# Delta rule: the sums of squares of queries and keys as one product, with the halves of the partitions added on VectorE

## The chip, the cores and the metric

The kernel runs on one core of a Trainium2 chip. The metric is the device time of one launch in microseconds, as the median of several runs. A profiled execution of the same program gives the trace from which the rows below come. TensorE is called PE (its weight loads PEld), VectorE is DVE, ScalarE is ACT and GpSimd is POOL, as in the profile.

## The reference, cut to what matters

Two transformer blocks over a sequence of 512 tokens of width 2048, in float32. The first block has a chunked gated delta rule with 8 heads of width 128; its queries and keys are normalised per token:

```
def l2norm(x):
    xf = x.astype(jnp.float32)
    return xf * lax.rsqrt(jnp.sum(xf * xf, axis=-1, keepdims=True) + EPS)
...
        qkv = causal_conv_silu(jnp.concatenate([d_q, d_k, d_v], axis=-1), conv_w[l])
        q, k, v = jnp.split(qkv, 3, axis=-1)
...
        q = l2norm(to_heads(q)) * DN_HEAD_DIM ** -0.5
        k = l2norm(to_heads(k))
```

The sum runs over the 128 channels of one head. In the kernel a head's queries lie as 128 partitions (channels) by 512 columns (tokens), so the sum is over partitions.

## The kernel before

Every projection is a `gemm` of one unit: 128 output channels by 512 tokens, summed over 16 tiles (`KT`) of the 2048 inputs. For accuracy each float32 operand is split in a high part (rounded to fp32r) and a low part, and each of the 16 tiles takes three products of 128x512: high times high, high times low, low times high. So a unit is 48 products. ACT makes the high part of a unit's weights (`hi`, L463), DVE the low part (`lo`, L925), each in four quarters, one or two units ahead; the SyncE queue loads the weights. Every engine has its own instruction list, written out by hand, and engines wait for each other on counting semaphores. What stands behind a waiting instruction on its engine waits too. Every product is recorded at L1619, so products are told apart by their tiles: `gemm<-act_hi,w_hi` and the like are the projections, `pb<-scratch` the small products of the delta rule, `pb<-parts,sums` the sums of squares.

A head of the delta rule has four units: queries (j = 0), keys (j = 1), gate, values. The function `beside` lays head h's four units (`part(j, k0, k1)`) as filler between the small dependent products of head h - 1: the inversion of a triangular matrix by seven levels (`level_u`, `level_w` on PE, `level` on DVE and ACT, a mask on POOL) and then the recurrence over four chunks. Heads 1 to 7 are turns of a hardware loop; head 0 stands before it, written out. Its `beside` is not there yet, so its units only have their own work around them. A last `beside`, without sums of squares, works off head 7.

For each of queries and keys the chain is this. PE ends the unit; DVE scales it (L1127), does the convolution (L1133, L1135) and a clamp (L1136); ACT makes the sigmoid (L470 to L472); DVE works off a level of the head before, takes two low weight quarters, then multiplies (L1144, `SS`, semaphore `dn_s`); ACT squares twice, once into the high part `NSH` and once in full into `SQ` (L476, L477, `dn_sq`), while DVE takes two more low quarters; DVE subtracts (L1147) to get the low part `NSL` (`dn_sl`); PE multiplies both parts with a matrix of minus ones into one bank (`norm_sum`, `dn_ss`); ACT takes the reciprocal root (L482, L483, `dn_r`); DVE scales the queries or keys with it (L1160, L1161) and goes to the next unit. Behind L1147 on DVE stands the next level: L1285, L1286, L1288 and L1290. Behind the squares of the queries on ACT stand four scalings of the values (L670). In `beside`, PE comes to `norm_sum` after tile 14 of the unit that follows, and in head 0 after tile 15.

The second block already sums the squares of its own queries and keys in one product: ACT squares the lower 64 partitions and the upper 64 into two tiles of 64 partitions (L866, L867), and DVE adds them in three instructions of 64 partitions (L1512 to L1514).

Of the kernel before, what the change touches and what calls it, by code (L numbers as in the profile page):

```python
# [12 lines left out]
P = 128  # L13
S = 512
D = 2048
KT = D // P
# [42 lines left out]
F32 = mybir.dt.float32  # L59
F32R = mybir.dt.float32r  # L60
ACT = mybir.ActivationFunctionType
ALU = mybir.AluOpType
# [25 lines left out]
def build(nc, w, w_ab, xT, memT, rows_in, consts, negatives, params, ws_t, bs_b, ln_rows, rel, x1_dram, rows_dram, way_v, way_w, outT):  # L88
    with ExitStack() as ctx:
        def sb(name, shape, dt=F32):  # L90
            return ctx.enter_context(nc.sbuf_tensor(name, shape, dt))
# [18 lines left out]
        parts = sb("parts", [P, 5 * S], F32R)  # L110
        sums = sb("sums", [P, 2 * P], F32R)
# [10 lines left out]
        pb = [ctx.enter_context(nc.psum_tensor(f"pb{i}", [P, S], F32)) for i in range(6)]  # L122

        def tl(i, n=1):
            return scratch[:, i * S:(i + n) * S]

        C = {n: cst[:, i * P:(i + 1) * P] for i, n in enumerate(CONSTS)}
        Y, E, SS, SQ = tl(0), tl(1), tl(2), tl(3)
# [14 lines left out]
        ML, VN, ST, OSQ, OR = tl(9, 2), tl(12)[:, 0:P], tl(12)[:, 2 * P:3 * P], tl(13), tl(13)  # L143
        ZN = tl(14)
        VD = tl(12)[:, P:2 * P]
        NSH, NSL, OSH, OSL = (parts[:, i * S:(i + 1) * S] for i in range(4))
        QA, KA, VA, SGA = (tl(i) for i in (4, 5, 6, 8))
        LB, SPB, WB = (scratch[:, i * S:i * S + NB * (NB + 1) // 2 * P] for i in (9, 12, 15))
        n = NB * (NB + 1) // 2 * P
# [47 lines left out]
        def pair(a, two):  # L197

            return a.rearrange("p (r two t) -> p r two t", two=2, t=P)[:, :, two, :]

        def turned(a):

            return pair(a, 1)[:, :, ::-1]
# [24 lines left out]
        H = P // 2  # L228
# [26 lines left out]
        sem = {n: ctx.enter_context(nc.semaphore(n)) for n in names}  # L255
# [197 lines left out]
        def _(act):  # L453
            st = Steps(act, sem["act_steps"])
            A = nc.scalar.activation
# [11 lines left out]
            def sigmoid(ready, n, done):  # L467

                act.wait_ge(sem[ready], n)
                st.then(A(E, SS, ACT.Exp, scale=-1.0))  # L470
                st.then(A(E, E, ACT.Ln, bias=1.0))
                A(E, E, ACT.Exp, scale=-1.0).then_inc(sem[done], 1)  # L472

            def squares(hi_part, whole, src, done):

                A(hi_part, src, ACT.Square)  # L476
                A(whole, src, ACT.Square).then_inc(sem[done], 1)  # L477

            def rsqrt(dst, src, scale, ready, n, done):

                act.wait_ge(sem[ready], n)
                st.then(A(dst, src, ACT.Ln, bias=eps[:, 0:1], scale=scale))  # L482
                A(dst, dst, ACT.Exp, scale=-0.5).then_inc(sem[done], 1)  # L483
# [169 lines left out]
            def level(h, k):  # L653
                if k == LEVELS - 1:
                    act.wait_ge(sem["y_ps"], h + 1)
                    A(YI, pb[4][:, :], ACT.Copy)
                act.wait_ge(sem["u_ps"], (LEVELS - 1) * h + k)
                if k < LEVELS - 1:
                    A(UI[:, 0:P], pb[2][:, 0:P], ACT.Copy).then_inc(sem["u_sb"], 1)  # L659
                else:  # L660
                    A(UI[:, 0:P], pb[2][:, 0:P], ACT.Copy, scale=bits(C_ODD, k))
                    A(UI[:, P:2 * P], pb[2][:, 0:P], ACT.Copy, scale=bits(C_EVEN, k)).then_inc(sem["u_sb"], 1)
# [16 lines left out]
            def scaled_values(h):  # L679
                act.wait_ge(sem["dv_in"], 64 * h + 64)  # L680
                scaled(h, lambda c: by_row(VB, NB)[:, c], VB, "beta")
# [6 lines left out]
            def dn_hi(h, j):  # L688
                hi(4 * h + (U_DN + j + 2), (U_DN + j) % 2)

            def q_or_k(h, j, p=None):
                if p is not None:
                    level(p, 3 + 2 * j)
                dn_hi(h, j)
                sigmoid("dn_y", 4 * h + j + 1, "dn_sig")
                if p is not None:
                    level(p, 4 + 2 * j)
                act.wait_ge(sem["dn_s"], 2 * h + j + 1)
                squares(NSH, SQ, SS, "dn_sq")
                if j == 0 and p is not None:  # L700
                    scaled_values(p)
                rsqrt(E, pb[0][:, :], -1.0, "dn_ss", 2 * h + j + 1, "dn_r")
# [31 lines left out]
            v_sig(3)  # L734
            v_var(3)
            q_or_k(0, 0)
            q_or_k(0, 1)
            z_of_head(0)
            v_of_head(0)
# [176 lines left out]
        def _(dve):  # L916
            st = Steps(dve, sem["dve_steps"])
            V = nc.vector
# [198 lines left out]
            def dn_lo(h, j, quarters=range(4)):  # L1117
                lo(4 * h + (U_DN + j + 2), (U_DN + j) % 2, quarters)

            def conv(h, j, tensor):  # L1120

                u0 = U_DN + j
                u = 4 * h + u0
                unit(u)
                if j or not isinstance(h, int):
                    dve.wait_ge(sem["dn_n"], 3 * h + tensor)
                V.tensor_tensor(SS, bank[u0 % 2][:, :], XR, ALU.mult).then_inc(sem["evac"], 1)  # L1127
                dve.wait_ge(sem["evac"], u + 1)

                def tap(k):  # L1130
                    return par[:, bass.ds(12 * h + (C_CONV + 4 * tensor + k), 1)]

                st.then(V.tensor_scalar(Y, SS, tap(3), None, ALU.mult))  # L1133
                for k in (2, 1, 0):
                    st.then(V.scalar_tensor_tensor(Y[:, 3 - k:], SS[:, :S - 3 + k], tap(k), Y[:, 3 - k:], ALU.mult, ALU.add))  # L1135
                V.tensor_scalar(SS, Y, SILU_FLOOR, None, ALU.max).then_inc(sem["dn_y"], 1)  # L1136

            def q_or_k(h, j, p=None, mid=None):
                conv(h, j, j)
                if p is not None:  # L1140
                    level(p, 3 + 2 * j)
                dn_lo(h, j, (0, 1))
                dve.wait_ge(sem["dn_sig"], 4 * h + j + 1)
                V.tensor_tensor(SS, Y, E, ALU.mult).then_inc(sem["dn_s"], 1)  # L1144
                dn_lo(h, j, (2, 3))
                dve.wait_ge(sem["dn_sq"], 2 * h + j + 1)
                V.tensor_tensor(NSL, SQ, NSH.bitcast(F32), ALU.subtract).then_inc(sem["dn_sl"], 1)  # L1147
                if p is not None:
                    level(p, 4 + 2 * j)
                    if j == 1:  # L1150
                        keys_of_state(p)
                if j == 1:
                    decay(h, p is None)
                if mid:
                    mid()
                dve.wait_ge(sem["dn_r"], 2 * h + j + 1)
                if j == 0 and p is not None:
                    dve.wait_ge(sem["qg"], h)
                scale = SCALE if j == 0 else 1.0
                V.scalar_tensor_tensor(pair([QT, KTT][j], 0), pair(SS, 0), scale, pair(E, 0), ALU.mult, ALU.mult)  # L1160
                V.scalar_tensor_tensor(pair([QT, KTT][j], 1), turned(SS), scale, turned(E), ALU.mult, ALU.mult)\  # L1161
                    .then_inc(sem["dn_n"], 1)
# [96 lines left out]
            def decay(h, first):  # L1259

                dve.wait_ge(sem["rows_in"], 32 * h + 32)
                if not first:
                    dve.wait_ge(sem["ai"], h)
                for c in range(NB):
                    ins = V.tensor_scalar(blk(DEC, c), blk(GROW, c),
                                          gate["gc"][:, bass.ds(h + DN * c, 1)], 0.0, ALU.subtract, ALU.min)
                ins.then_inc(sem["dec_in"], 1)

            def keys_of_state(h):
                V.tensor_tensor(KGT, KB, EG, ALU.mult).then_inc(sem["kbg"], 1)  # L1270
# [65 lines left out]
            z_of_head(0)  # L1336
            v_of_head(0)
            with dve.Fori(1, DN) as h:
                st.enter(h - 1, 3 * 4 + 2 + 2 + 8)
                q_or_k(h, 0, h - 1)  # L1340
                q_or_k(h, 1, h - 1)
                z_of_head(h, h - 1)
                v_of_head(h, h - 1)
                st.leave(DN - 1)
# [272 lines left out]
        def _(pe):  # L1617
            def mm(out, a, b, start=True, stop=True, skip=False):
                return nc.tensor.matmul(out, a, b, start=start, stop=stop, skip_group_check=skip)  # L1619
# [148 lines left out]

            def norm_sum(h, j):
                pe.wait_ge(sem["dn_sl"], 2 * h + j + 1)  # L1770
                mm(pb[0][:, :], sums[:, P:2 * P], NSH, True, False)
                mm(pb[0][:, :], sums[:, P:2 * P], NSL, False, True).then_inc(sem["dn_ss"], 1)

            def dn_gemm(h, j, k0, k1):
                gemm(4 * h + (U_DN + j), (U_DN + j) % 2, k0, k1)
# [8 lines left out]
                    ins = mm(pb[2 + g][:, c * P:(c + 1) * P], blk(VTOK, c * GM + g), blk(wsT[:, :], g))  # L1784
                ins.then_inc(sem["sp_o"], 1)
            for j in range(2):
                dn_gemm(0, j + 1, 0 if j else 6, 15)
                norm_sum(0, j)
                dn_gemm(0, j + 1, 15, KT)

            def products(h):

# [114 lines left out]
                    at = 15  # L1907
                part(3, at, KT)

            dn_gemm(0, 3, 0, 8)  # L1910
            products(0)
            dn_gemm(0, 3, 8, KT)
            with pe.Fori(1, DN) as h:
# [191 lines left out]
```

## Time and profile before

| | us |
|---|---|
| median of 3 runs (lowest, highest) | 1892.02 (1891.56, 1894.4) |
| the profiled execution: its own time | 1891.41 |
| the profiled execution: its span, first to last instruction | 1889.9 |
| PE busy in the span | 1874.8 |
| DVE busy | 1202.9 |
| ACT busy | 838.4 |

The span is what the trace covers; the execution's own time is 1.5 us more. Busy time is the union of an engine's instructions in the span. PE is busy 99% of it, so the kernel's time is PE's work plus the few stretches in which PE waits. Products overlap: one is recorded for about 0.39 us, but the next starts about 0.23 us after it.

### The profile page before, as it was taken

The numbers are of one execution on the slowest core, as the hardware profiler recorded it, in microseconds if no ns is written. First come the engines' busy times: TensorE is split into PE (matmuls) and PEld (weight loads), VectorE is DVE, ScalarE is ACT, GpSimd is POOL, SyncE is SP. The second block draws the span as 40 slices with busy tenths as digits, with TensorE's granted clock in tenths as the row PEclk, the third lists the DMA queues.
The fourth block names the chain that finished last, engine by engine and source line by source line (L and its number), as shares of the span: only waits on it lengthen the run. The fifth ranks groups of instructions, "written<-read, shape, count | busy, mean of one in ns | idle before, by whom it ended". The sixth has DMA issues, their size and how long they took to land.

```text
span 1889.9 us, 26855 instructions
## 1 busy us (share of the span) xinstructions
PE 1874.8 (99%) x8848; PEld 1556.6 (82%) x8848; DVE 1202.9 (64%) x2246; ACT 838.4 (44%) x1645; POOL 112.1 (6%) x172
## 2 busy tenths in 40 slices
PE   9999999999999999999999999999999999999999
PEld 7788888888888888888888888888888888888887
DVE  6564687788777865734467575757575757576333
ACT  5653455454454544523344343434343434344111
POOL 0100011101111010001000000000000000000100
PEclk9999999999999999999999999999999999999999
DMA  8722333233332322344333434343434343433441
GB/s 329 288 100 72 84 111 101 100 89 100 100 98 102 90 88 101 121 146 144 141 121 110 153 113 149 111 148 110 146 114 141 118 138 122 136 119 130 147 153 67
DMA packets 67666, 238.64 MB, mean 126 GB/s; under 512 B 8352, under 2 KB 32544, under 8 KB 47136
## 3 DMA queue, kind: packets, MB, share of 16 engines
q1 hardware_dynamic: 57744, 202.40, 30.9%
q0 software_dynamic: 9728, 35.49, 6.8%
q8 instruction: 29, 0.48, 0.1%
q14 instruction: 21, 0.17, 0.0%
q10 hardware_dynamic: 144, 0.10, 0.0%
HBM read 211.32 MB, written 26.64 MB: 126 GB/s over the span
## 4 chain that ended last, share of the span: by engine, by line
PE 87%; DVE 8%; issue 2%; DMA 2%; ACT 1%; DVEq 0%; SPq 0%; POOL 0%; ACTq 0%
PE gemm L1619 75%; PE pb L1619 12%; DVE scratch L1135 1%; DVE w_lo L925 1%; DMA scratch<-in_w_ab 1%; DVE act_lo L934 1%; PE pb L1622 0%; DVE scratch L1127 0%; DMA raw<-in_w 0%; DMA way_w<-scratch 0%; DVE scratch L1133 0%; DVE scratch L1286 0%; ACT w_hi L463 0%; DVE scratch L1285 0%; DVE turn_t L1223 0%
## 5 line engine op out<-in xcount | busy, mean ns | idle before, releaser
L1619 PE MATMUL gemm<-act_hi,w_hi 128*128 128x512 f32 x2304 | 918.0, 398 | 0.2 <-DVE act_lo L934 0.2
L1619 PE MATMUL gemm<-act_lo,w_hi 128*128 128x512 f32 x2320 | 902.9, 389 | 1.6 <-DVE w_lo L925 1.6
L1619 PE MATMUL gemm<-act_hi,w_lo 128*128 128x512 f32 x2304 | 899.3, 390 | 0.0
L1619 PEld LDWEIGHTS gemm<-act_hi,w_lo 128*128 128x128 f32 x2304 | 432.4, 188 | 93.1
L1619 PEld LDWEIGHTS gemm<-act_lo,w_hi 128*128 128x128 f32 x2320 | 436.5, 188 | 85.9 <-ACT w_hi L463 1.9
L463 ACT ACTIVATE w_hi<-raw 128x512 fp32r<-128x512 f32 x616 | 337.1, 619 | 378.5 <-PE gemm L1619 357.3
L1619 PEld LDWEIGHTS gemm<-act_hi,w_hi 128*128 128x128 f32 x2304 | 433.3, 188 | 83.2 <-issue 0.8
L925 DVE TENSOR_TENSOR w_lo<-raw,w_hi 128x512 fp32r<-128x512 f32 x624 | 398.7, 694 | 152.2 <-ACT w_hi L463 146.0
L1619 PEld LDWEIGHTS pb<-scratch 128*128 128x128 f32 x932 | 135.4, 192 | 33.5 <-issue 8.1
L1619 PE MATMUL pb<-scratch 128*128 128x128 f32 (+3 forms) x932 | 141.9, 279 | 7.2 <-DVE scratch L1288 5.1
L1474 DVE SCALAR_TENSOR_TENSOR scratch<-gemm,scratch 128x512 f32<-128x512 f32 x24 | 16.6, 691 | 93.6 <-PE gemm L1619 93.6
L403 POOL TENSOR_TENSOR scratch<-scratch,cst 128x256 f32<-128x256 f32 x56 | 47.4, 852 | 416.3 <-DVE scratch L1199 242.1
L470 ACT ACTIVATE scratch<-scratch 128x512 f32<-128x512 f32 x56 | 35.2, 628 | 80.3 <-DVE scratch L1136 46.9
L1135 DVE SCALAR_TENSOR_TENSOR scratch<-scratch,par 128x511 f32<-128x511 f32 (+2 forms) x72 | 54.0, 750 | 9.7 <-DVE scratch L1133 2.5
L797 ACT ACTIVATE scratch<-big 128x512 f32 (+1 forms) x16 | 10.1, 632 | 108.7 <-DVE big L1388 108.7
L482 ACT ACTIVATE scratch<-pb,eps 128x512 f32<-128x512 f32 x41 | 28.1, 685 | 60.9 <-PE pb L1619 60.9
L1388 DVE TENSOR_TENSOR big<-gemm,scratch 128x512 f32 (+1 forms) x16 | 11.0, 687 | 69.2 <-PE gemm L1619 69.2
L659 ACT ACTIVATE scratch<-pb 128x128 f32<-128x128 f32 x40 | 11.0, 276 | 77.9 <-PE pb L1619 77.9
L1446 DVE TENSOR_TENSOR w_lo_t<-scratch,w_hi_t 128x640 fp32r<-128x640 f32 x30 | 23.4, 821 | 31.4 <-ACT w_hi_t L833 31.4
L436 POOL DMA_DIRECT2D scratch<-in_rel x7 | 3.8, 538 | 637.1 <-DVE scratch L1537 637.1
L833 ACT ACTIVATE w_hi_t<-scratch 128x640 fp32r<-128x640 f32 x30 | 20.5, 731 | 47.0 <-DMA scratch<-way_w 47.0
L472 ACT ACTIVATE scratch<-scratch 128x512 f32<-128x512 f32 x56 | 35.4, 632 | 1.8
(301 smaller groups left out, 1662.5 us busy)
## 6 DMA issues: line engine op xcount, KB each, us to landing
raw<-in_w SPq DMA_DIRECT2D x154, 1024.0 KB, 4.8
way_w<-scratch SPq DMA_DIRECT2D x15, 640.0 KB, 5.1
scratch<-way_w SPq DMA_DIRECT2D x60, 160.0 KB, 3.2
scratch<-in_rows_in POOLq DMA_DIRECT2D x6, 1024.0 KB, 8.3
scratch<-way_v SPq DMA_DIRECT2D x96, 64.0 KB, 1.9
big<-in_xT POOLq DMA_DIRECT2D x4, 1024.0 KB, 9.5
scratch<-rows POOLq DMA_DIRECT2D x16, 256.0 KB, 6.2
way_v<-turn_t SPq DMA_DIRECT2D x16, 256.0 KB, 2.0
```

The costliest lines, as they stand in the source:

```text
L403: nc.gpsimd.tensor_tensor(v3(blk(ML, NB * (k % 2), 2)), pair(AT, 0), C[f"level{k}"].rearrange("p (c t) -> p c t", c=1).broadcast_to([P, 2, ...
L463: A(w_hi[slot][:, c], raw[slot][:, c], ACT.Copy).then_inc(sem["hi"], 1)
L470: st.then(A(E, SS, ACT.Exp, scale=-1.0))
L472: A(E, E, ACT.Exp, scale=-1.0).then_inc(sem[done], 1)
L482: st.then(A(dst, src, ACT.Ln, bias=eps[:, 0:1], scale=scale))
L833: A(in_order(WBH, SLOTS)[:, s], by_row(WB, SLOTS)[:, s], ACT.Copy).then_inc(sem["a_wh"], 1)
L925: V.tensor_tensor(w_lo[slot][:, c], raw[slot][:, c], w_hi[slot][:, c].bitcast(F32), ALU.subtract)\
L934: V.tensor_tensor(act_lo[:, t], big[:, t], act_hi[:, t].bitcast(F32), ALU.subtract).then_inc(sem["act_lo"], 1)
L1135: st.then(V.scalar_tensor_tensor(Y[:, 3 - k:], SS[:, :S - 3 + k], tap(k), Y[:, 3 - k:], ALU.mult, ALU.add))
L1446: V.tensor_tensor(in_order(WBL, SLOTS)[:, s], by_row(WB, SLOTS)[:, s], in_order(WBH, SLOTS)[:, s].bitcast(F32), ALU.subtract).then_inc(sem ...
L1474: V.scalar_tensor_tensor(dst, bank[slot(j)][:, :], SCALE if j == 0 else 1.0, R12, ALU.mult, ALU.mult)\
L1619: return nc.tensor.matmul(out, a, b, start=start, stop=stop, skip_group_check=skip)
```

## The change

ACT no longer squares 128 partitions twice. It squares the lower 64 partitions of `SS` into the lower half of `SQ`, and the upper 64 into the lower half of `E`. DVE adds the two halves twice: once with the result rounded to fp32r into the lower half of `NSH`, once in full into `SQ`; then it waits for itself and writes the difference of the two into the upper half of `NSH`. `NSH` then holds 64 partitions of high parts and 64 of low parts, and one product with the matrix of minus ones sums them all. `NSL` is gone. In head 0 the sum is also moved: it stands after the end of the unit and the first tile of the next one, two tiles later than before. The loop's count of DVE's own waits grows by two.

```
@@ -143,7 +143,7 @@
         ML, VN, ST, OSQ, OR = tl(9, 2), tl(12)[:, 0:P], tl(12)[:, 2 * P:3 * P], tl(13), tl(13)
         ZN = tl(14)
         VD = tl(12)[:, P:2 * P]
-        NSH, NSL, OSH, OSL = (parts[:, i * S:(i + 1) * S] for i in range(4))
+        NSH, OSH, OSL = (parts[:, i * S:(i + 1) * S] for i in (0, 2, 3))
         QA, KA, VA, SGA = (tl(i) for i in (4, 5, 6, 8))
         LB, SPB, WB = (scratch[:, i * S:i * S + NB * (NB + 1) // 2 * P] for i in (9, 12, 15))
         n = NB * (NB + 1) // 2 * P
@@ -696,7 +696,8 @@
                 if p is not None:
                     level(p, 4 + 2 * j)
                 act.wait_ge(sem["dn_s"], 2 * h + j + 1)
-                squares(NSH, SQ, SS, "dn_sq")
+                A(SQ[0:H, :], SS[0:H, :], ACT.Square)
+                A(E[0:H, :], SS[H:P, :], ACT.Square).then_inc(sem["dn_sq"], 1)
                 if j == 0 and p is not None:
                     scaled_values(p)
                 rsqrt(E, pb[0][:, :], -1.0, "dn_ss", 2 * h + j + 1, "dn_r")
@@ -1144,7 +1145,9 @@
                 V.tensor_tensor(SS, Y, E, ALU.mult).then_inc(sem["dn_s"], 1)
                 dn_lo(h, j, (2, 3))
                 dve.wait_ge(sem["dn_sq"], 2 * h + j + 1)
-                V.tensor_tensor(NSL, SQ, NSH.bitcast(F32), ALU.subtract).then_inc(sem["dn_sl"], 1)
+                V.tensor_tensor(NSH[0:H, :], SQ[0:H, :], E[0:H, :], ALU.add)
+                st.then(V.tensor_tensor(SQ[0:H, :], SQ[0:H, :], E[0:H, :], ALU.add))
+                V.tensor_tensor(NSH[H:P, :], SQ[0:H, :], NSH[0:H, :].bitcast(F32), ALU.subtract).then_inc(sem["dn_sl"], 1)
                 if p is not None:
                     level(p, 4 + 2 * j)
                     if j == 1:
@@ -1336,7 +1339,7 @@
             z_of_head(0)
             v_of_head(0)
             with dve.Fori(1, DN) as h:
-                st.enter(h - 1, 3 * 4 + 2 + 2 + 8)
+                st.enter(h - 1, 3 * 4 + 2 + 2 + 8 + 2)
                 q_or_k(h, 0, h - 1)
                 q_or_k(h, 1, h - 1)
                 z_of_head(h, h - 1)
@@ -1768,8 +1771,7 @@
 
             def norm_sum(h, j):
                 pe.wait_ge(sem["dn_sl"], 2 * h + j + 1)
-                mm(pb[0][:, :], sums[:, P:2 * P], NSH, True, False)
-                mm(pb[0][:, :], sums[:, P:2 * P], NSL, False, True).then_inc(sem["dn_ss"], 1)
+                mm(pb[0][:, :], sums[:, P:2 * P], NSH).then_inc(sem["dn_ss"], 1)
 
             def dn_gemm(h, j, k0, k1):
                 gemm(4 * h + (U_DN + j), (U_DN + j) % 2, k0, k1)
@@ -1784,9 +1786,9 @@
                     ins = mm(pb[2 + g][:, c * P:(c + 1) * P], blk(VTOK, c * GM + g), blk(wsT[:, :], g))
                 ins.then_inc(sem["sp_o"], 1)
             for j in range(2):
-                dn_gemm(0, j + 1, 0 if j else 6, 15)
+                dn_gemm(0, j + 1, 1 if j else 6, KT)
+                dn_gemm(0, j + 2, 0, 1)
                 norm_sum(0, j)
-                dn_gemm(0, j + 1, 15, KT)
 
             def products(h):
 
@@ -1907,7 +1909,7 @@
                     at = 15
                 part(3, at, KT)
 
-            dn_gemm(0, 3, 0, 8)
+            dn_gemm(0, 3, 1, 8)
             products(0)
             dn_gemm(0, 3, 8, KT)
             with pe.Fori(1, DN) as h:
```

On VectorE, in the loop over the heads at the queries, before the change (the rows from the last low weight quarter to the level behind; `ISA` and `REGISTER_ALU` rows are waits and register arithmetic):

```order
L925 TENSOR_TENSOR w_lo<-raw,w_hi 128x512
L1146 ISA
L1147 TENSOR_TENSOR parts<-scratch,parts 128x512
L1282 REGISTER_ALU
L1285 SCALAR_TENSOR_TENSOR scratch<-pb,par,scratch 128x8x16
L1286 SCALAR_TENSOR_TENSOR scratch<-pb,par,scratch 128x8x16
```

The same place after the change:

```order
L926 TENSOR_TENSOR w_lo<-raw,w_hi 128x512
L1147 ISA
L1148 TENSOR_TENSOR parts<-scratch 64x512
L1149 TENSOR_TENSOR scratch<-scratch 64x512
L76 REGISTER_ALU
L1150 TENSOR_TENSOR parts<-scratch,parts 64x512
L1285 REGISTER_ALU
L1288 SCALAR_TENSOR_TENSOR scratch<-pb,par,scratch 128x8x16
L1289 SCALAR_TENSOR_TENSOR scratch<-pb,par,scratch 128x8x16
```

One instruction has become three, of half the partitions and the same 512 columns, and all three stand ahead of the level (L1285 before, L1288 now).

On TensorE in head 0, at the sum for the queries, before the change (`parts,sums` is the sum):

```order
L1619 MATMUL gemm<-act_hi,w_lo 128x512
L1619 MATMUL pb<-parts,sums 128x512 x2
L1619 MATMUL gemm<-act_hi,w_hi 128x512
L1619 MATMUL gemm<-act_lo,w_hi 128x512
L1619 MATMUL gemm<-act_hi,w_lo 128x512
```

The same place after the change:

```order
L1622 MATMUL gemm<-act_hi,w_lo 128x512
L1622 MATMUL gemm<-act_hi,w_hi 128x512
L1622 MATMUL gemm<-act_lo,w_hi 128x512
L1622 MATMUL gemm<-act_hi,w_lo 128x512
L1622 MATMUL gemm<-act_hi,w_hi 128x512
L1622 MATMUL gemm<-act_lo,w_hi 128x512
L1622 MATMUL gemm<-act_hi,w_lo 128x512
L1622 MATMUL pb<-parts,sums 128x512
```

Two products have become one, and it stands behind six products of the projections that stood behind it before. In the loop its place is the same and only the count falls from two to one.

## Rows read from the trace of the kernel before

**Rows 1.** The page: busy us of each engine (share of the span) and instructions.

```profile
PE 1874.8 (99%) x8848; PEld 1556.6 (82%) x8848; DVE 1202.9 (64%) x2246; ACT 838.4 (44%) x1645; POOL 112.1 (6%) x172
```

**Rows 2.** Waits, 228 to 735 us: engine and line, for whom; total us, times, longest.

```profile
PEld pb L1619 <- DVE scratch L1302: 5.9, 24, 0.4
PE pb L1619 <- DVE scratch L1288: 5.1, 6, 1.1
PEld pb L1619 <- DVE parts L1147: 1.8, 7, 0.6
```

**Rows 3.** Timeline of DVE, queries of head 3: start, length, line, [idle before].

```profile
401.38 1.28 DVE L925 TENSOR_TENSOR w_lo<-raw,w_hi 128x512 fp32r<-128x512 f32 x2
402.68 0.69 DVE L1147 TENSOR_TENSOR parts<-scratch,parts 128x512 fp32r<-128x512 f32 x1
...
404.14 0.44 DVE L1290 STREAM_TRANSPOSE scratch<-scratch 128x256 f32<-128x256 f32 x1
405.57 0.43 DVE L1160 SCALAR_TENSOR_TENSOR scratch<-scratch 128x256 f32<-128x256 f32 x1 [1.00 <-ACT scratch L483]
```

**Rows 4.** Timeline of ACT, the same place.

```profile
401.49 0.63 ACT L476 ACTIVATE parts<-scratch 128x512 fp32r<-128x512 f32 x1 [1.29 <-DVE scratch L1144]
402.03 0.62 ACT L477 ACTIVATE scratch<-scratch 128x512 f32<-128x512 f32 x1
```

**Rows 5.** Timeline of PE, the same place.

```profile
403.48 0.68 PE L1619 MATMUL pb<-parts,sums 128*128 128x512 f32 x2
403.99 0.39 PE L1619 MATMUL gemm<-act_hi,w_hi 128*128 128x512 f32 x1
```

**Rows 6.** Groups by line and form: count, busy us, mean ns, idle before.

```profile
L1147 DVE TENSOR_TENSOR parts<-scratch,parts 128x512 fp32r<-128x512 f32 x16 | 11.1, 692 | 3.7 <-ACT scratch L477 3.6
L1514 DVE TENSOR_TENSOR parts<-scratch,parts 64x512 fp32r<-64x512 f32 x16 | 11.0, 685 | 0.5
```

**Rows 7.** Timeline of DVE in the second block, which sums squares in one product.

```profile
1020.03 0.68 DVE L1512 TENSOR_TENSOR parts<-scratch 64x512 fp32r<-64x512 f32 x1 [1.34 <-ACT scratch L867]
1020.64 0.68 DVE L1513 TENSOR_TENSOR scratch<-scratch 64x512 f32<-64x512 f32 x1
1021.35 0.68 DVE L1514 TENSOR_TENSOR parts<-scratch,parts 64x512 fp32r<-64x512 f32 x1
```

**Rows 8.** Timeline of ACT, the same place in the second block.

```profile
1018.72 0.63 ACT L866 ACTIVATE scratch<-scratch 64x512 f32<-64x512 f32 x1 [1.53 <-DVE scratch L1510]
1019.37 0.63 ACT L867 ACTIVATE scratch<-scratch 64x512 f32<-64x512 f32 x1
```

**Rows 9.** Timeline, keys of head 3: DVE, then PE.

```profile
415.30 0.69 DVE L1147 TENSOR_TENSOR parts<-scratch,parts 128x512 fp32r<-128x512 f32 x1 [0.52 <-ACT scratch L477]
417.17 0.59 DVE L1295 TENSOR_TENSOR scratch<-scratch,pb 64x128 f32<-64x128 f32 x2 [1.18 <-PE pb L1619]
...
419.77 0.42 DVE L1160 SCALAR_TENSOR_TENSOR scratch<-scratch 128x256 f32<-128x256 f32 x1 [0.50 <-ACT scratch L483]
...
417.72 0.62 PE L1619 MATMUL pb<-parts,sums 128*128 128x512 f32 x2
...
419.57 0.38 PE L1619 MATMUL pb<-scratch 128*128 128x128 f32 x2
```

**Rows 10.** Timeline, queries of head 1: DVE, then PE.

```profile
283.14 0.69 DVE L1147 TENSOR_TENSOR parts<-scratch,parts 128x512 fp32r<-128x512 f32 x1
...
285.17 0.62 PE L1619 MATMUL pb<-parts,sums 128*128 128x512 f32 x2
285.63 0.40 PE L1619 MATMUL gemm<-act_hi,w_hi 128*128 128x512 f32 x1
```

**Rows 11.** Timeline of PE, keys of head 0.

```profile
246.91 0.73 PE L1619 MATMUL pb<-parts,sums 128*128 128x512 f32 x2
247.48 0.40 PE L1619 MATMUL gemm<-act_hi,w_hi 128*128 128x512 f32 x1
```

**Rows 12.** Timeline of DVE in the recurrence, head 2.

```profile
431.42 0.29 DVE L1302 TENSOR_TENSOR scratch<-scratch,pb 128x128 f32<-128x128 f32 x1 [0.65 <-PE pb L1619]
```

More of the change, by code:

```diff
@@ L145, in build @@
         VD = tl(12)[:, P:2 * P]
-        NSH, NSL, OSH, OSL = (parts[:, i * S:(i + 1) * S] for i in range(4))
+        NSH, OSH, OSL = (parts[:, i * S:(i + 1) * S] for i in (0, 2, 3))
         QA, KA, VA, SGA = (tl(i) for i in (4, 5, 6, 8))
@@ L698, in q_or_k @@
                 act.wait_ge(sem["dn_s"], 2 * h + j + 1)
-                squares(NSH, SQ, SS, "dn_sq")
+                A(SQ[0:H, :], SS[0:H, :], ACT.Square)
+                A(E[0:H, :], SS[H:P, :], ACT.Square).then_inc(sem["dn_sq"], 1)
                 if j == 0 and p is not None:
@@ L1146, in q_or_k @@
                 dve.wait_ge(sem["dn_sq"], 2 * h + j + 1)
-                V.tensor_tensor(NSL, SQ, NSH.bitcast(F32), ALU.subtract).then_inc(sem["dn_sl"], 1)
+                V.tensor_tensor(NSH[0:H, :], SQ[0:H, :], E[0:H, :], ALU.add)
+                st.then(V.tensor_tensor(SQ[0:H, :], SQ[0:H, :], E[0:H, :], ALU.add))
+                V.tensor_tensor(NSH[H:P, :], SQ[0:H, :], NSH[0:H, :].bitcast(F32), ALU.subtract).then_inc(sem["dn_sl"], 1)
                 if p is not None:
@@ L1338, in _ @@
             with dve.Fori(1, DN) as h:
-                st.enter(h - 1, 3 * 4 + 2 + 2 + 8)
+                st.enter(h - 1, 3 * 4 + 2 + 2 + 8 + 2)
                 q_or_k(h, 0, h - 1)
@@ L1770, in norm_sum @@
                 pe.wait_ge(sem["dn_sl"], 2 * h + j + 1)
-                mm(pb[0][:, :], sums[:, P:2 * P], NSH, True, False)
-                mm(pb[0][:, :], sums[:, P:2 * P], NSL, False, True).then_inc(sem["dn_ss"], 1)
+                mm(pb[0][:, :], sums[:, P:2 * P], NSH).then_inc(sem["dn_ss"], 1)
             def dn_gemm(h, j, k0, k1):
@@ L1786, in _ @@
             for j in range(2):
-                dn_gemm(0, j + 1, 0 if j else 6, 15)
+                dn_gemm(0, j + 1, 1 if j else 6, KT)
+                dn_gemm(0, j + 2, 0, 1)
                 norm_sum(0, j)
-                dn_gemm(0, j + 1, 15, KT)
             def products(h):
@@ L1908, in beside @@
                 part(3, at, KT)
-            dn_gemm(0, 3, 0, 8)
+            dn_gemm(0, 3, 1, 8)
             products(0)
```

## The prediction

> **What bounds the kernel now.** I read the page first: PE is busy 1874.8 of 1889.9 us, the others at most 64% [rows 1]. So a change counts only by the products that it takes from PE and by the time that PE waits. The second view was the list of waits in the delta rule's stretch, 228 to 735 us, since all 16 sums of squares of this change lie there (two for each of 8 heads). It shows who makes PE wait: DVE, at L1302 of the recurrence (24 times), at L1288 of a level (6 times, 5.1 us), and at L1147, the very instruction that the change replaces, 7 times, 1.8 us [rows 2]. The third view was the timeline around L1147, to see how much room there is. It differs by place:
>
> - queries of heads 2 to 7 (head 3 shown): L1147 ends at 403.37, PE's sum starts at 403.48 [rows 3, 5]. PE is already waiting here. 0.11 us is what passes from the end on DVE to the product.
> - keys of heads 1 to 7: L1147 ends at 415.99, the sum starts at 417.72 [rows 9]. Room: 1.73 less 0.11, so 1.62 us.
> - queries of head 1: it ends at 283.83, the sum starts at 285.17 [rows 10]. Room: 1.23 us.
> - keys of head 0: PE waits, the longest of the seven waits, 0.6 us [rows 2, 11].
>
> At L1147 in head 3 two things come together. ACT's second square ends at 402.65, DVE's low weight quarters at 402.66, and L1147 starts at 402.68 [rows 3, 4]. Neither is ahead, so whatever is added on either of them is added to PE's wait.
>
> **What the change adds on DVE and ACT.** The trace of before has the new form, in the second block. The three additions of 64x512 start at 1020.03 and the last ends at 1022.03: 2.00 us from start to signal, against 0.69 us for L1147 [rows 7, 3]. Half the partitions do not make it cheaper: 685 ns for 64x512 against 692 ns for 128x512 [rows 6]. So DVE's signal comes 1.31 us later. On ACT the first pair takes 402.65 - 401.49 = 1.16 us, because the second square starts 0.54 us after the first and overlaps its end; in the second block's form it starts only after the first has ended, 0.65 us later, and the pair takes 1020.00 - 1018.72 = 1.28 us [rows 4, 8]. That is 0.12 us more. Together the signal `dn_sl` comes **1.43 us later**. The bounds of this: 1.31 if ACT's pair keeps its overlap here, and about 1.5 if the register arithmetic for the self-wait costs as much again as the 0.10 us that the wait costs in [rows 7] (0.61 us between the first two starts, 0.71 between the next two). I take 1.43, since the rows are the same instructions in the same kernel.
>
> The Trainium skill, page "VectorE: DVE Perf Modes", section "The DRAIN you can't avoid", holds that a semaphore between two VectorE instructions costs nothing extra; by it the three would take 0.10 us less and the whole sum would be some 0.7 us lower. The trace disagrees with that by its 0.71 against 0.61 us. The same page's "Rules for kernel authors" tells authors to cut the number of VectorE instructions, which speaks against this change.
>
> **What it takes from PE.** One product at each of 16 places. Where PE doesn't wait, the two sums and the next projection start 0.46 us apart in all (285.17 to 285.63), so one is worth 0.23 us [rows 10]. Where PE has waited, 403.48 to 403.99 is 0.51 us for two; after a stop the first takes 0.28 and the second 0.23, so the gain is again 0.23 us [rows 5].
>
> **The sum, place by place.**
>
> - Queries, heads 2 to 7: + 1.43 - 0.23 = + 1.20 us each, six times: **+ 7.2 us**.
> - Queries, head 1: the signal is at 283.83 + 1.43 = 285.26, the sum can start at 285.37 instead of 285.17, and the next projection at 285.65 instead of 285.63: **0.0**.
> - Keys, heads 1 to 7: 1.43 is less than the room of 1.62 us, PE doesn't wait, and a product is gone: 7 x - 0.23 = **- 1.6 us**. The level behind it on DVE, L1295, starts at 417.17, after 1.18 us of idling for PE [rows 9]. Now DVE is free 1.4 to 1.5 us later than before and L1295 starts about 0.3 us late. The products that need it start at 419.57, and behind it stands L1160, before which DVE idles 0.50 us. I cost that at nothing. If that cover is gone it is 0.3 us a head, 2 us in all, and this is a rival below.
> - Head 0: the sum for the queries has room and moves six products (1.38 us) later, less the product saved: its result, ACT's root and DVE's whole next unit come 1.15 us later. On top of that the fold for the keys is 1.43 us longer. So the sum for the keys starts at 246.91 + 1.15 + 1.43 = 249.49. Before, the next projection started at 247.48 [rows 11], and the six moved ones would have been done at 248.86; now the one behind the sum starts some 0.34 us after it (first product after a long stop: 0.57 less 0.23, [rows 11]), at 249.83: **+ 1.0 us**. DVE then is about 2.3 us behind its old place (2.58 less the second product) and PE only 1.0. But PE waits for L1288 in six turns only [rows 2], so not in head 1's, where DVE has room to catch up; I add only 0.1.
>
> What else stands behind the fold: on DVE at the queries the level (L1285 to L1290) ends at 404.58 before; 1.5 us later is 406.1, still ahead of L1160, which waited 1.00 us for ACT until 405.57 and now comes at about 406.8 with PE's shift [rows 3]. On ACT the four scalings start later and have over a microsecond. No DMA depends on any of this, and DVE's added 16 x 1.35 = 22 us of work is in itself free at 64% busy. PE's other waits (L1288, L1302) keep their size: DVE idles for PE in between, 0.65 us at L1302 [rows 12] and 1.00 us at L1160, so both engines shift together.
>
> Sum: 7.2 + 0.0 - 1.6 + 1.1 = **+ 6.7 us**. The profiled execution took 1891.4 us, 0.6 less than the median of the runs, and would take 1898.1; on the median of 1892.0 the forecast is **1898.7 us**, slower by 0.35%.
>
> **The rivals.**
>
> 1. *The wait is given back later* (the other side: not slower). PE waits 5.1 us in six turns for L1288 because DVE is behind [rows 2]. If DVE's lag were its own and not tied to PE, a PE that arrives 1.2 us late would find L1288 done and get back 0.85 us a turn. Then the queries cost 6 x 0.35 = 2.1 us, the sum is 1.6 us, and the time 1893.6. It decides once more than 0.5 us a turn comes back. For it: DVE is late at the level in every one of these turns. Against it: DVE idles for PE 0.65 us in the recurrence before [rows 12], so the work from there to the level starts later by as much as PE does. Chance 0.10.
> 2. *The fold isn't late* (not slower). If the signal came less than 0.5 us later, the sum would be zero, as the places that wait are 6 + 1 and the saved products 3.7 us. With no delay at all the time is 1892.0 - 3.7 = 1888.3. Against it stand 16 folds of 2.0 us in the same trace [rows 7]. Chance 0.04.
> 3. *The keys' sum costs too.* Its room is 1.62 us against 1.43, and L1295 and L1160 have 0.3 and 0.5 us. If each of seven turns loses 0.3 to 0.5 us there, it is 2 to 3.5 us more: 1901 to 1902. Chance 0.14.
>
> My own case has 0.72. Its own range is 1896.5 to 1900: down by 0.12 and 0.10 us a turn, up by 0.2 us a turn.
>
> **How the numbers follow.** A measurement of this kernel tells about 0.2%, 3.8 us, from no change. Slower by over that: my case but for its lowest end and rival 3, 0.83. Within it: rival 1, half of rival 2 and that end, 0.14. Faster: 0.03. The range reaches from 1895.0 to 1902.5; what it leaves out is rival 2, most of rival 1 and the top of rival 3.
>
> **What would show it.** Right: PE's waits for the fold's last instruction grow from 1.8 us in 7 to about 11 in 7 or 8 (six of 1.6, one near 1.9, perhaps one at head 1); the fold lasts 2.0 us sixteen times; L1288's wait for PE's level stays near 5 us; the count of `pb<-parts,sums` falls by 16. Wrong: waits at the queries near 0.2 us as before, a wait for the level that has shrunk, or waits at the keys. The weakest steps are that ACT and DVE meet so closely ahead of L1147 in all six turns, and that DVE's shift stays tied to PE's.

## The result, and the profile after

The changed kernel took **1897.48 us** (median of 7 runs, 1896.74 to 1900.27); the kernel before, on the same chip, 1892.4 (median of 7; one of its launches took 6700.69 us, and without it the median is 1892.2). The ratio is 1.003, 95% interval 1.002 to 1.0039: slower by 5.1 us, 0.3%. Forecast were 1898.7 us and + 6.7. The profiled execution took 1896.74 us, its span 1895.2 (+ 5.3).

The page, its first part, to be read beside [rows 1]:

```profile
span 1895.2 us, 26869 instructions
...
PE 1872.8 (99%) x8832; PEld 1553.7 (82%) x8832; DVE 1224.1 (65%) x2278; ACT 840.9 (44%) x1645; POOL 112.1 (6%) x172
```

PE has 16 products and 2.0 us of work less, DVE 32 instructions and 21.2 us more. The kernel lost 5.3 us while its busiest engine did less, so the loss lies in PE's idle time. The list of waits from 228 to 742 us (engine and line, for whom; total us, times, longest) says where:

```profile
PEld pb L1622 <- DVE parts L1150: 12.3, 8, 2.0
...
PE pb L1622 <- DVE parts L1150: 8.9, 7, 1.6
...
PEld pb L1622 <- DVE scratch L1305: 6.0, 24, 0.4
PE pb L1622 <- DVE scratch L1291: 5.2, 6, 1.2
DVE scratch L1298 <- PE pb L1622: 5.2, 1, 5.2
```

L1150 is the fold's last instruction and stands in the place of L1147 in [rows 2]: 1.8 us in 7 has become 12.3 in 8 for the weight load, 8.9 in 7 for the product. The prediction put the first at about 11 in 7 or 8. L1305 and L1291 are the former L1302 and L1288. Their waits are as before (5.9 and 5.1 us), so nothing was given back there.

Queries of head 3, beside [rows 3 to 5]. Timeline of ACT, then DVE, then PE:

```profile
401.60 0.63 ACT L699 ACTIVATE scratch<-scratch 64x512 f32<-64x512 f32 x1 [1.29 <-DVE scratch L1145]
402.24 0.63 ACT L700 ACTIVATE scratch<-scratch 64x512 f32<-64x512 f32 x1
```

```profile
402.09 0.68 DVE L926 TENSOR_TENSOR w_lo<-raw,w_hi 128x512 fp32r<-128x512 f32 x1
402.90 0.68 DVE L1148 TENSOR_TENSOR parts<-scratch 64x512 fp32r<-64x512 f32 x1
403.51 0.68 DVE L1149 TENSOR_TENSOR scratch<-scratch 64x512 f32<-64x512 f32 x1
404.22 0.68 DVE L1150 TENSOR_TENSOR parts<-scratch,parts 64x512 fp32r<-64x512 f32 x1
404.94 0.35 DVE L1288 SCALAR_TENSOR_TENSOR scratch<-pb,par,scratch 128x128 f32<-128x128 f32 x1
...
406.89 0.42 DVE L1163 SCALAR_TENSOR_TENSOR scratch<-scratch 128x256 f32<-128x256 f32 x1 [0.66 <-ACT scratch L483]
```

```profile
403.35 0.40 PE L1622 MATMUL gemm<-act_hi,w_lo 128*128 128x512 f32 x1
404.96 0.50 PE L1622 MATMUL pb<-parts,sums 128*128 128x512 f32 x1 [1.21 <-DVE parts L1150]
405.30 0.39 PE L1622 MATMUL gemm<-act_hi,w_hi 128*128 128x512 f32 x1
```

The squares on ACT now follow one another without overlap: 402.87 - 401.60 = 1.27 us. The fold starts at 402.90 and ends at 404.90, 2.00 us, and PE's sum starts 0.06 us after it. PE has been idle for 1.21 us in the middle of a projection for which everything else is there.

Keys of head 3, beside [rows 9]. DVE, then PE:

```profile
416.73 0.69 DVE L1148 TENSOR_TENSOR parts<-scratch 64x512 fp32r<-64x512 f32 x1 [0.64 <-ACT scratch L700]
...
418.05 0.68 DVE L1150 TENSOR_TENSOR parts<-scratch,parts 64x512 fp32r<-64x512 f32 x1
418.76 0.58 DVE L1298 TENSOR_TENSOR scratch<-scratch,pb 64x128 f32<-64x128 f32 x2
...
420.84 0.42 DVE L1163 SCALAR_TENSOR_TENSOR scratch<-scratch 128x256 f32<-128x256 f32 x1
```

```profile
418.78 0.40 PE L1622 MATMUL gemm<-act_hi,w_lo 128*128 128x512 f32 x1
419.01 0.40 PE L1622 MATMUL pb<-parts,sums 128*128 128x512 f32 x1
419.25 0.39 PE L1622 MATMUL gemm<-act_hi,w_hi 128*128 128x512 f32 x1
```

The same fold ends at 418.73, PE's sum comes at 419.01, and the products around it are 0.23 us apart: no stop. L1298, which idled 1.18 us for PE before, now starts right after the fold. L1163, the former L1160, idled 0.50 us for ACT before and now doesn't. The fold has taken these two idle times and nothing else: against PE's sum, which is 1.29 us later than in [rows 9], L1298 starts 0.30 us later than L1295 did and L1163 0.22 us earlier than L1160.

**Where the 5.3 us lie.** To compare traces I counted PE's products in each, leaving out the sums, and took the starts of the one behind the first 1000 (211.59 us in the kernel before) and of the one behind the first 3300 (668.49). Between them lie all 16 sums of squares that the change touches, with the same other products in every kernel here; the last part of the delta rule, from the end of head 6's recurrence on, comes after it. Changed against before, this stage is **6.54 us longer**: 0.95 in head 0, 1.19 to 1.21 at the sum for the queries of each of heads 2 to 7 (7.20 in all), 0.23 less at the sum for the keys of each of heads 1 to 7 (1.61 in all), and 0.03 at the queries of head 1. Each sum is measured from the last product ahead of it to the second behind it. What comes after it is 0.4 us longer, and what comes ahead of it, which the change doesn't touch, was 1.65 us shorter in this one execution. In the experiments the part ahead of the stage came out from 2.1 us shorter to 1.3 us longer than in the execution of before, and the part behind it from 0.2 us shorter to 3.5 us longer (the last with the queries alone, in the second block, which no edit touches). So I judge each kernel by its stage, and by the medians of the runs. In the ten runs of the table below the change, the difference of the medians lies within 0.6 us of that of the stage; in the changed kernel itself the two are 1.5 us apart.

### The profile page after: what moved, and what is told of

Its sections match the earlier page's. It is cut to its first block, busy times and chain, and to the rows that moved or that the text cites. A ratio compares the mean times of both kernels' runs of the same rounds, so it can differ in the third digit from the quotient of the medians.

```text
span 1895.2 us, 26869 instructions
## 1 busy us (share of the span) xinstructions
PE 1872.8 (99%) x8832; PEld 1553.7 (82%) x8832; DVE 1224.1 (65%) x2278; ACT 840.9 (44%) x1645; POOL 112.1 (6%) x172
## 4 chain that ended last, share of the span: by engine, by line
PE 84%; DVE 10%; issue 3%; DMA 1%; ACT 1%; DVEq 0%; SPq 0%; ACTq 0%
PE gemm L1622 72%; PE pb L1622 12%; DVE scratch L1136 2%; DVE w_lo L926 2%; DVE act_lo L935 1%; DVE scratch L1128 0%; PE pb L1625 0%; DMA raw<-in_w 0%; DMA way_w<-scratch 0%; DVE scratch L1134 0%; DVE scratch L1289 0%; DVE parts L1150 0%; DVE scratch L1145 0%; DVE scratch L1288 0%; DVE scratch L1149 0%
```

## The experiments

All medians are of 5 to 11 runs, each beside runs of the kernel before on the same chip (1892.05, 1891.96 and 1891.68 us in the three groups). Here are the numbers in one table; "stage" is the difference from before in the stretch just defined:

| kernel | stage, us | median, us | ratio to before, 95% interval |
|---|---|---|---|
| changed | + 6.54 | 1897.48 | 1.003 [1.002, 1.0039] |
| fold at the keys of heads 1 to 7 alone | - 1.52 | 1890.45 | 0.9993 [0.9984, 1.0002] |
| the same, second group of runs | - 1.69 | 1889.63 | 0.9989 [0.998, 0.9998] |
| fold at the queries of heads 1 to 7 alone | + 7.43 | 1899.79 | 1.0037 [1.0024, 1.0051] |
| changed, a second product in the sum | + 10.48 | 1902.39 | 1.0058 [1.0044, 1.0071] |
| before, one product and no fold | - 3.66 | 1887.75 | 0.9976 [0.9967, 0.9985] |
| before, head 0's sums moved | + 0.04 | 1891.9 | 0.9999 [0.9991, 1.0008] |
| changed, head 0's sums at their old place | + 7.50 | 1899.17 | 1.0042 [1.003, 1.0054] |
| changed, queries' sum two tiles later | + 4.84 | 1897.29 | 1.0027 [1.0016, 1.0037] |
| changed, queries' chain started earlier | + 2.78 | 1894.42 | 1.0013 [1.0004, 1.0021] |
| keys alone, queries' chain started earlier | - 1.99 | 1889.82 | 0.9988 [0.9979, 0.9997] |

My theory: the loss is the later signal at the six queries where PE has no room; DVE's work as such is free, and the products saved are worth 0.23 us each. Rivals tested below: the fold costs at the keys too or wherever DVE does more; the saved product is worth nothing; head 0's move is what costs; the wait can be moved to where there is room.

### The fold at the keys alone, and at the queries alone

The kernel before, with the fold's lines and the single product only where

```
if j == 1 and not isinstance(h, int):    # the keys' kernel
if j == 0 and not isinstance(h, int):    # the queries' kernel
```

holds, that is in the loop over heads 1 to 7. Expected of the keys:

> The fold and the single product at the keys of heads 1 to 7 alone; the queries and head 0 are as in the kernel before. Theory A (the loss is the later signal at places where PE already waits, and the keys have room for it): PE does not wait at the keys, seven products go, 7 x 0.23 = 1.6 us less than before, DVE's wait for PE ahead of L1295's level shrinks from 1.2 us by about the fold's 1.4 to nothing. Rival B (the loss is VectorE's added work as such, wherever it stands): 3 us slower than before, half of the change's loss.

Expected of the queries:

> The fold and the single product at the queries of heads 1 to 7 alone. Theory A: the whole loss of the loop is here, six times 1.20 us, so 7.2 us more than before, more than the whole change costs; PE waits for the fold 1.6 us in each of heads 2 to 7 and not or hardly in head 1. Rival B (added work as such): 3 us more than before.

The keys alone: stage - 1.52 us, 0.23 less at each of the seven sums, the rest scattered in steps of 0.1 us and less. The queries alone: + 7.43 us, of which 7.2 at the six sums of heads 2 to 7 and 0.2 at a product that waits for the level in head 3's turn. Waits, keys' kernel first (L1156 is the old instruction for the low part, L1154 the fold's last):

```profile
PEld pb L1628 <- DVE parts L1156: 1.8, 7, 0.6
```

```profile
PEld pb L1628 <- DVE parts L1154: 10.3, 7, 1.7
...
PE pb L1628 <- DVE parts L1154: 7.3, 6, 1.2
...
PEld pb L1628 <- DVE parts L1156: 0.6, 1, 0.6
```

The page of both, keys first:

```profile
PE 1874.4 (99%) x8841; PEld 1555.8 (82%) x8841; DVE 1212.4 (64%) x2260; ACT 839.2 (44%) x1645; POOL 112.0 (6%) x172
```

```profile
PE 1876.4 (99%) x8841; PEld 1556.2 (82%) x8841; DVE 1213.0 (64%) x2260; ACT 840.1 (44%) x1645; POOL 112.4 (6%) x172
```

Both add the same seven folds and some 10 us of work to DVE, and take the same seven products from PE. One gains 1.5 us, the other loses 7.4. It is the place that decides, not the work. The keys' kernel makes PE wait no more than before; the rival that the keys cost too is refuted. Its first ratio didn't tell it from no change, so I had it timed again:

> The kernel with the fold at the keys of heads 1 to 7 alone, timed once more beside the one with the earlier start. By the trace's stage it gains 1.5 us; its first comparison gave a ratio of 0.9993 with an interval that just takes in 1. I expect -1.5 us again, ratio 0.9992. If the gain in the stage were lost elsewhere, the ratio would be 1.000.

Stage - 1.69 us, ratio 0.9989, interval just below 1, where the first just took it in. With both stages shorter I take this version to beat both kernels, by 0.1% (2.05 us in these runs, 1.60 in the first).

### What a product is worth

In the changed kernel the sum is made of two products again, the second a repeat of the first (so the sums come out doubled):

```
 pe.wait_ge(sem["dn_sl"], 2 * h + j + 1)
-mm(pb[0][:, :], sums[:, P:2 * P], NSH).then_inc(sem["dn_ss"], 1)
+mm(pb[0][:, :], sums[:, P:2 * P], NSH, True, False)
+mm(pb[0][:, :], sums[:, P:2 * P], NSH, False, True).then_inc(sem["dn_ss"], 1)
```

> The changed kernel with the product of each of the 16 sums made twice, which doubles the sums of squares. Theory A: a product is worth 0.23 us also where PE has just waited, so 16 x 0.23 = 3.7 us more than the changed kernel, about 9 to 10 us more than the kernel before. Rival C (where PE waits, a second product is free): 10 x 0.23 = 2.3 us more than the changed kernel at most.

Stage + 10.48, that is 3.94 above the changed kernel: 0.25 us for each of 16 products. The other side, the kernel before without the product of the low parts (which leaves them out of the sum) and without a fold:

> The kernel before with the product of the low part NSL left out of the 16 sums (the low part is still computed, not summed), so the sum misses it. It shows what the saved products are worth if the fold cost nothing. Theory A: 16 x 0.23 = 3.7 us less than before, 1888.3. Rival: PE's waits fill up with the time saved and nothing is gained in heads 2 to 7, 1 to 2 us less.

Stage - 3.66 us, median 4.2 below: 0.23 us each, 0.22 to 0.24 at each of the 16 sums. So what the change takes from PE is really given, in full, also at the queries. It is worth 3.7 us in all. At six queries it gives 1.4, and since they still lost 7.2, the fold costs 8.6 there.

### Head 0

The move of head 0's sums without the fold, in the kernel before:

```
-dn_gemm(0, j + 1, 0 if j else 6, 15)
+dn_gemm(0, j + 1, 1 if j else 6, KT)
+dn_gemm(0, j + 2, 0, 1)
 norm_sum(0, j)
-dn_gemm(0, j + 1, 15, KT)
 ...
-dn_gemm(0, 3, 0, 8)
+dn_gemm(0, 3, 1, 8)
```

> The kernel before with only the two sums of head 0 moved two tiles later. By the chain: the queries' sum 1.4 us later puts VectorE's next unit 1.4 us later, which the keys' sum, also moved by 1.4 us, just takes in; 0.0 to 0.2 us more than before. Rival: the move alone is the 1.0 us that head 0 costs.

And the changed kernel with this edit undone:

> The changed kernel with the two sums of head 0 at their old places. By the chain: the fold is late by 0.2 us at the queries, VectorE's four instructions behind it push L1160 by 0.5 us, and the keys' sum starts 0.5 + 1.4 us later than before with nothing put ahead of it: head 0 costs 1.7 us instead of 1.0, so 0.7 us more than the changed kernel. Rival: moving the sums gains nothing and the time is the changed kernel's.

The move alone costs 0.04 us, which is nothing that these traces can tell. With the fold and the old place head 0 costs 1.67 us instead of 0.95, and the longest wait for the fold in the list of waits grows from 2.0 to 2.4 us:

```profile
PEld pb L1622 <- DVE parts L1150: 13.1, 9, 2.4
```

The move is a partial remedy for the fold, worth 0.7 us. The remaining 0.2 us between the two stages lies in steps of 0.1 us and less in later heads.

### The queries' sum later

In the changed kernel the sum of the queries in heads 1 to 7 stands behind the last two tiles of its projection instead of ahead of them:

```
 part(j, 11 + j, 14)
-if h is not None:
+if h is not None and j == 2:
     norm_sum(h, j - 1)
 part(j, 14, KT)
+if h is not None and j == 1:
+    norm_sum(h, j - 1)
```

> The changed kernel with the queries' sum two tiles (1.4 us) later in the loop, after tile 16 instead of after tile 14. Rival D (PE simply comes to the sum too early, and the wait is saved if other work is put ahead): the wait of 1.6 us at the queries falls to 0.2 and stays away, 6 x 1.4 = 8 us less than the changed kernel, 2 to 3 us less than the kernel before. Theory E (the turn of the loop is a chain through VectorE, and its lateness is handed on): the wait at the sum goes and one of about 1.0 us comes at the next level's product, for which POOL's mask is late; gain at most 0.4 us a turn, 2 us in all, still slower than before by 3 us.

The median is 1897.29, no gain that the runs can tell; the stage is 1.7 us shorter, of the 7.3 us that PE stops in six turns and that six products of 0.23 us in between, 1.38 a turn, could have hidden. The waits:

```profile
PEld pb L1625 <- issue: 6.4, 7, 1.0
...
PEld pb L1622 <- DVE parts L1150: 5.3, 14, 2.0
...
PE pb L1625 <- DVE scratch L1291: 3.6, 7, 0.6
...
PE pb L1622 <- DVE parts L1150: 1.6, 1, 1.6
```

The wait for the fold has gone down as it should: from 8.9 to 1.6 us for the product, only head 0's is left. The two rows with L1625, in seven turns, stood nowhere before. L1625 is the transpose, in the last of the two levels behind the sum. PE there in head 3, then DVE:

```profile
415.50 0.63 PE L1625 MATMUL pb<-cst,scratch 128*128 128x128 f32 x4 [0.50 <-DVE scratch L1291]
```

```profile
411.49 0.75 DVE L1136 SCALAR_TENSOR_TENSOR scratch<-scratch,par 128x511 f32<-128x511 f32 x1 [0.16 <-DVE scratch L1134]
412.40 1.65 DVE L1136 SCALAR_TENSOR_TENSOR scratch<-scratch,par 128x510 f32<-128x510 f32 x2 [0.16 <-DVE scratch L1136]
414.08 0.43 DVE L1137 TENSOR_SCALAR scratch<-scratch 128x512 f32<-128x512 f32 x1
414.43 0.34 DVE L1288 SCALAR_TENSOR_TENSOR scratch<-pb,par,scratch 128x128 f32<-128x128 f32 x1
...
415.06 0.29 DVE L1291 TENSOR_TENSOR scratch<-scratch 128x128 f32<-128x128 f32 x1
```

DVE works without a pause worth the name from the scaling with the root on (its longest idle time is the 0.16 us shown), and ends L1291 at 415.35; PE comes to it and waits. Set product against product with before, such a turn falls back by 0.12 us at the level behind the sum and by 0.65 to 0.77 at these transposes. The sum's result, ACT's root and all that DVE does behind them come later by as much as the sum was moved. I had expected this handing on, but at the level behind the sum and not mostly at the last one, and I had put what stays of the loss at 3 us and not 4.8.

### The chain started earlier

The opposite remedy: not the consumer later, but the producer earlier, with the same work. At the queries DVE makes the low parts of one quarter of the weights ahead of the multiply instead of two, two behind it, and the last one behind the level:

```
+early = j == 0 and p is not None
-dn_lo(h, j, (0, 1))
+dn_lo(h, j, (0,) if early else (0, 1))
 ...
-dn_lo(h, j, (2, 3))
+dn_lo(h, j, (1, 2) if early else (2, 3))
 ...
     level(p, 4 + 2 * j)
+    if early:
+        dn_lo(h, j, (3,))
```

> The changed kernel with one low weight quarter of the queries' unit moved on VectorE, in the loop, from ahead of the multiplication L1144 to behind the level, so that the multiplication, the squares and the fold start 0.6 us earlier while VectorE's work is the same. Theory (PE waits for the end of this chain at the queries, at 1 : 1): the wait at the queries falls from 1.6 to 1.0 us in heads 2 to 7, 3.6 us less than the changed kernel. Rival (VectorE's work in the turn is the bound and its order doesn't matter): the time of the changed kernel.

Stage + 2.78, which is 3.76 less than the changed kernel: 0.60 us at each of six sums, the 0.60 us from the start of one quarter to the next, and 0.26 at the queries of head 1. There the changed kernel had gained nothing by its saved product, because its signal was just late; with the earlier signal the product's 0.23 us come through. The theory on record had the six and not head 1. PE at the queries of head 3:

```profile
405.06 0.50 PE L1625 MATMUL pb<-parts,sums 128*128 128x512 f32 x1 [0.61 <-DVE parts L1151]
405.39 0.40 PE L1625 MATMUL gemm<-act_hi,w_hi 128*128 128x512 f32 x1
```

The stop is 0.61 us instead of 1.21. DVE's work is unchanged, ACT's and PE's too, so this is the signal's lateness by itself, and it is paid one for one. The median is 2.5 us above the kernel before. The same order in the keys' kernel, where the queries have no fold:

> The keys of heads 1 to 7 have the fold and one product, everything else is as before, and at the queries of heads 1 to 7 DVE makes one quarter of the next weights' low parts before the multiply instead of two, so that the chain of squares starts about 0.6 us earlier. My theory: the keys give 7 x -0.22 = -1.5 us as in the run with the keys alone. At six queries PE waited 0.2 us for the low part of the squares (1.8 us in seven turns, 0.6 of them in head 0) and restarted 0.05 us late; with a signal 0.6 us earlier both go, 6 x -0.25 = -1.5 us. In all -3.0 us, about 1889, and the wait for the instruction that makes the low part falls from 1.8 us in 7 turns to 0.6 in one. Rival: as in the run in which the sum was moved, the wait is handed on to the level behind the sum, which comes later on DVE against PE now that PE doesn't stop: then the wait for the level grows by what is saved at the sum and the time is that of the keys alone, -1.5 us.

```profile
PE pb L1631 <- DVE scratch L1300: 5.1, 6, 1.1
...
PEld pb L1631 <- DVE parts L1157: 0.6, 1, 0.6
```

The wait for the low part is gone from the six queries, as my theory had it, and the level's wait (L1300) hasn't grown, so the rival fell. But the stage is only 0.3 to 0.5 us shorter than that of the keys alone, not 1.5. What stood on record as a wait of 0.2 us a turn was the weight load's, which runs ahead of the product; the product itself was hardly late. Laid over one another, the two traces part by 0.05 to 0.06 us at each of these sums. By their medians the two can't be told apart.

## Why the prediction was right

The direction, the mechanism and nearly all terms held; the median came out 1.2 us below the forecast, inside its range. One part of the good fit is luck, and is named below.

- *The signal 1.43 us later.* ACT's pair took 1.27 us (1.28 forecast), the fold 2.00 us. In head 3 PE's product just ahead of the sum starts 0.11 us later than before (403.35 against 403.24); against that, the fold's start is 0.11 us later than L1147's and its end 1.42. PE's sum starts only 0.06 us after it and not 0.11, so it is 1.37 us late. That ACT and DVE meet ahead of the fold in all six turns, one of the two steps I called weakest, holds: six shifts of 1.19 to 1.21 us.
- *The product, 0.23 us.* Measured 0.23 and 0.25. After the long stop the product behind the sum comes 0.34 us after it and not 0.28, so the gain at these six is 0.51 - 0.34 = 0.17 net of the slower restart. The sum of 1.43 - 0.23 = 1.20 was met by 1.37 - 0.17 = 1.20: PE's lateness and the gain each came out 0.06 us smaller, and that the two cancel is luck.
- *Queries of heads 2 to 7, + 7.2.* The changed kernel: + 7.20, the six shifts added; the queries alone: + 7.2 at the same six sums.
- *Queries of head 1, 0.0.* It was 0.0, with PE's sum at 285.32 and the next projection at 285.65 in the time of before; 285.37 and 285.65 were forecast. The weight load waits 0.4 us there, the product's end doesn't.
- *Keys of heads 1 to 7, - 1.6.* Measured - 1.6 at the seven sums, in the changed kernel and with the keys alone, whose whole stages gave - 1.5 and - 1.7. The level behind starts 0.3 us late, as forecast, and costs nothing.
- *Head 0, + 1.1.* Measured + 0.95, with the sum for the keys at 249.43 in the time of before (249.49 forecast). The 0.1 added for head 1 didn't come.
- *The sum, + 6.7.* The stage measures + 6.54. The medians differ by only 5.1, and the profiled spans by 5.3. The span's part of that gap is the stretch ahead of the delta rule, 1.65 us shorter in this execution and not a step of the sum. That the medians' gap has the same cause isn't shown, since one execution of each kernel has a trace; the interval (3.8 to 7.4 us) holds 6.5.
- *The range.* The case's own lower end, 1896.5, doesn't follow from its terms: 0.12 and 0.10 us less a turn make 1.3 us in six turns, so 1897.4. The median of 1897.48 lies just above that.
- *Rival 1, given back later.* Refuted: the wait for L1288 was 5.1 us in six turns and that for its successor is 5.2. The tie by which PE and DVE shift together in the recurrence held.
- *Rival 2, the fold isn't late.* Refuted by 16 folds of 2.00 us. *Rival 3, the keys cost too.* Refuted by the keys alone.
- *The Trainium skill*, page "VectorE: DVE Perf Modes", section "The DRAIN you can't avoid": by it the semaphore between DVE's second and third addition costs nothing. The fold of the changed kernel starts them at 402.90, 403.51 and 404.22, so 0.61 and 0.71 us apart, as in the second block. The prediction read the 0.10 us as the price of the wait. These rows alone don't show it, because the third addition also differs in writing the upper partitions; the last section has rows on either, and there a wait alone costs about 0.1 us, so the measurement decides. The same page's advice (section "Rules for kernel authors") to cut the number of VectorE instructions turned out to depend on the place: 14 more of them cost nothing at the keys, and 12 more at six queries cost 8.6 us.

One reading was too simple. I wrote that PE "is already waiting" at the queries before the change. It was at the edge: the run with the earlier chain and no fold shows under 0.1 us a turn to be had there.

## What to carry to other kernels

A busiest engine at 99% makes it tempting to buy its products with work on an engine at 64%; but the price is the lateness of the signal where PE needs it, not the work, so look at each place for the room between the producer's end and the consumer's start. The same edit can be worth - 0.23 us at one place and + 1.2 at the next: apply it where there is room, and here the keys alone beat both kernels. Where a signal is late, starting its chain earlier paid back one for one; moving its consumer later mostly handed the wait to what hangs on the consumer. And a saved product counts only where its signal comes in time: at the queries of head 1 it was worth nothing until the chain started earlier.

## What the runs showed of the hardware

- On ACT a pair of squares of 64x512 with the second writing elsewhere and reading the upper partitions takes 1.27 us, the pair of 128x512 squares of the kernel before 1.16 us: the second begins 0.64 us after the first instead of 0.54. Whether it is the half number of partitions or the step to the other half that ends the overlap isn't shown by any run here.
- On VectorE two things each took away an overlap of 0.1 us. One is a wait of the engine for its own last instruction, on the same partitions: the second starts 0.72 us after the first (first fence, kernel before), where two low weight quarters in a row start 0.60 us apart. The other is the place behind an instruction that wrote the upper partitions, here without such a wait: L1288 starts 0.72 us after L1150 in the changed kernel (404.22, 404.94), where L1285 started 0.61 us after L1147 (second fence, kernel before). The fold's third addition has both, at 0.71 us, so no run shows that it would start earlier without the wait; and the step back to the lower partitions costs the level behind the fold 0.1 us more.

```profile
432.95 0.69 DVE L1198 TENSOR_TENSOR scratch<-pb,scratch 128x512 f32<-128x512 f32 x1
433.67 0.42 DVE L1199 TENSOR_TENSOR scratch<-scratch 128x256 f32<-128x256 f32 x1
```

```profile
402.68 0.69 DVE L1147 TENSOR_TENSOR parts<-scratch,parts 128x512 fp32r<-128x512 f32 x1
403.29 0.35 DVE L1285 SCALAR_TENSOR_TENSOR scratch<-pb,par,scratch 128x128 f32<-128x128 f32 x1
```

- A stop changes the restart, and its length hardly matters: the product behind the sum starts 0.34 us after it when PE has idled 1.21 us, 0.33 when it has idled 0.61 us (the earlier chain), and 0.33 at the queries of head 1, where no stop of PE is listed but the sum's weight load waited 0.41 us. In flow it is 0.23. In [rows 5], after a stop too short to be listed, the sum's two products and the next took 0.51 us, 0.28 and 0.23 if the second is as in flow.
- A wait listed for the weight load alone (0.2 us in six turns) was worth 0.05 to 0.06 us of PE's time a turn when it was taken away.
